# First stage of a decoder step in column parts, with the pool half of a projection ahead of the layer norm and a first query of one token tile

### What does this kernel compute?

```
z = rmsnorm(h, g_mix) @ w_in              # 512 pool columns, 512 val, 512 gate
ya = pool_mixer(z[..., :512])             # trailing means over 2/4/8/16 tokens minus the token, map per group
u  = val * sigmoid(gate)
y  = depthwise_conv(u, 31 taps) + b_dw    # causal, per channel
yb = silu(layernorm(y, ln_g, ln_b))
h  = h + concat(ya, yb) @ w_out
q  = rmsnorm(h, g_ffn) @ w_q              # 8 heads x 2 halves x 128
s  = q . sub_keys                         # 128 keys per half; top 16 of each half
eidx = 16 best of the 256 sums            # per token and head
h  = h + sum_k gate_k * gelu(h_n . u_tab[eidx_k]) * v_tab[eidx_k]     # rows of 4 KB
h  = h + (p @ w_ple_proj) * sigmoid(rmsnorm(h, g_ple) @ w_ple_gate)   # then the final rmsnorm
```

### What does the change do?

The diff does the following.

- The 544 columns are cut at 256 (parts of 256 and 288). The first product (now a gate group) begins when four tiles are transposed and two normalised, and the first 256 columns of channel group 0 are gated and convolved ahead of the other 256, in two sets of 31 taps.
- The order of the input products changes: each gate ahead of its val, pool groups between.
- Of the last channel group, the taps of prompt columns 384 to 511 (tile 3) run on GpSimd, with two instructions for a tap, after its last trailing means.
- The pool half of the output projection (four of the eight contraction chunks, for all eight output groups) runs as products of its own ahead of the layer norm; ScalarE copies them to SBUF and GpSimd adds them to the residual. After the layer norm only the other four chunks are left. The layer norm and what follows go part by part.
- In the expert stage the query of half 0 runs ahead of the token moments, and takes tile 0 alone; so do those of halves 1, 2 and 3. The other three tiles of these four halves are queries of their own, whose scores are held in a buffer and picked in blocks 6 and 7. The first two rankings then wait for picks of tile 0 alone, and twelve query units instead of eight run ahead of the loop. The sample's moments and folded copies move from the stage's start to blocks 18 and 19, and the loads of two gain vectors go from ScalarE's queue to SyncE's.

```diff
 TA = SA + TS
-NHA = 2
-HA = TA // NHA
-LASTA = SA - HA
+CUT = 256
...
 SAMPLE = slice(SA, TA)
-ORDER = (("val", 0), ("gate", 0), ("val", 1), ("gate", 1), ("pool", 0), ("val", 2), ("gate", 2), ("pool", 1),
-         ("val", 3), ("gate", 3), ("pool", 2), ("pool", 3))
+SPANS = (slice(0, CUT), slice(CUT, TA))
+ORDER = (("gate", 0), ("val", 0), ("pool", 0), ("gate", 1), ("val", 1), ("pool", 1), ("pool", 2), ("gate", 2),
+         ("val", 2), ("pool", 3), ("gate", 3), ("val", 3))
 W_RING = 4
 WQ_RING = 3
+SHARED = SA - P
 
...
+                    if k == 0:
+                        nc.gpsimd.tensor_scalar(u, src, tap[:, 0:1], tap[:, TAPS:TAPS + 1], ALU.mult, ALU.add).then_inc(share_conved, 1)
+                    else:
+                        chain.step(nc.gpsimd.tensor_scalar(scaled_src, src, tap[:, k:k + 1], None, ALU.mult))
+                        pool.wait_ge(share_conved, k)
+                        nc.gpsimd.tensor_tensor(u, u, scaled_src, ALU.add).then_inc(share_conved, 1)
+
+            def add_part(n):
+
+                pool.wait_ge(part_out, n + 1)
+                nc.gpsimd.tensor_tensor(M.hT[:, n, 0:TA], M.hT[:, n, 0:TA], part[:, n, :], ALU.add).then_inc(part_added, 1)
 
             pool.wait_ge(counted, MC)
             save(0)
             trailing_means(0, WINDOWS[0])
             save(1)
             trailing_means(1, WINDOWS[1])
+            trailing_means(2, WINDOWS[2])
             save(2)
-            trailing_means(2, WINDOWS[2])
+            trailing_means(3, WINDOWS[3])
             save(3)
-            trailing_means(3, WINDOWS[3])
+            share_of_taps()
+            for n in range(DC):
+                add_part(n)
 
         @block.scalar
...
             act.wait_ge(small_out, 2)
             for g, w in enumerate(WINDOWS):
...
-
-                    act.wait_ge(summed, c - 1)
-                nc.scalar.activation(lnsq[c % 2][:, :], mix[:, MC + c, :], ACT.Square).then_inc(squared, 1)
...
-                nc.scalar.activation(lnstd[:, th * HA:(th + 1) * HA], gate[:, th, 0:HA], ACT.Sqrt, bias=M.eps[:, 0:1]).then_inc(rooted, 1)
-            for c in range(MC):
-                act.wait_ge(normed, c + 1)
...
+
+                        act.wait_ge(summed, MC * th + c - 1)
+                    nc.scalar.activation(lnsq[c % 2][:, cols], mix[:, MC + c, cols], ACT.Square).then_inc(squared, 1)
+            for th, cols in enumerate(SPANS):
+                act.wait_ge(summed, MC * (th + 1))
+                nc.scalar.activation(lnstd[:, cols], gate_cols[:, cols], ACT.Sqrt, bias=M.eps[:, 0:1]).then_inc(rooted, 1)
+            for th, cols in enumerate(SPANS):
+                for c in range(MC):
+                    act.wait_ge(normed, MC * th + c + 1)
+                    nc.scalar.activation(mix[:, MC + c, cols], mix[:, MC + c, cols], ACT.Silu,
+                                         scale=M.vec[:, VEC["ln_g"] + c:VEC["ln_g"] + c + 1],
+                                         bias=M.vec[:, VEC["ln_b"] + c:VEC["ln_b"] + c + 1]).then_inc(silued, 1)
+            nc.scalar.activation(std[:, n_all + 1:n_all + 2], M.eps[:, :], ACT.Sqrt)
+            for th, cols in enumerate(SPANS):
+                for n in range(DC):
+                    act.wait_ge(added, DC * th + n + 1)
+                    if n >= 2:
+
+                        act.wait_ge(totalled, DC * th + n)
+                    nc.scalar.activation(osq[n % 2][:, cols], M.hT[:, n, cols], ACT.Square).then_inc(squared, 1)
...
                 pe.wait_ge(w_in[n % W_RING], 16 * (n // W_RING + 1))
-                for th in range(NHA):
-                    for c in range(DC):
...
-                last.then_inc(w_used, 1)
+                for c in range(DC):
...
+            pe.wait_ge(x_out, n_tiles)
+            pe.wait_ge(x_made, 2)
+            product(0, gate_cols, 0).then_inc(opened, 1)
...
+            pe.wait_ge(x_out, n_all)
+            product(1, val_cols, 0).then_inc(opened, 1)
...
+            product(0, gate_cols, 1).then_inc(w_used, 1)
+            product(1, val_cols, 1).then_inc(w_used, 1)
             for n, (kind, i) in enumerate(ORDER):
+                if n < 2:
+                    continue
...
+                elif kind == "gate":
+
+                    pe.wait_ge(sigmoid, gate_count(i - 1))
+                    product(n, gate_cols, 0)
+                    product(n, gate_cols, 1).then_inc(w_used, 1)
...
+                    pe.wait_ge(gated, gate_count(i - 1))
+                    product(n, val_cols, 0)
+                    product(n, val_cols, 1).then_inc(w_used, 1)
...
+            pe.wait_ge(wp_in, 16)
+            pe.wait_ge(half_out, 2 * MC)
+            for g in range(MC):
+                pe.wait_ge(windowed, g + 1)
+                for th, cols in enumerate(SPANS):
+                    if g > 0:
+
+                        pe.wait_ge(map_out, 2 * (g - 1) + th + 1)
+                    nc.tensor.matmul(small[:, th, 0:cols.stop - cols.start], M.wp[:, g, :], mix[:, g, cols],
+                                     start=True, stop=True).then_inc(mapped, 1)
...
+            pe.wait_ge(map_out, 2 * MC)
+            pe.wait_ge(w_used, len(ORDER))
+            for n in range(DC):
+                pe.wait_ge(out_in[n // W_RING], 16 * W_RING)
+                if n >= 2:
+
+                    pe.wait_ge(part_out, n - 1)
+                for cols in SPANS:
+                    for k in range(MC):
+                        last = nc.tensor.matmul(results[n % 2][:, cols], w_out[n][:, k, :], mix[:, k, cols], start=(k == 0), stop=(k == MC - 1))
+                last.then_inc(parted, 1)
+            pe.wait_ge(part_out, DC)
+            pe.wait_ge(saved, 2 * MC)
             for j, (src, at, n) in enumerate(jobs):
-
-                pe.wait_ge(half_out, NHA * MC)
-                if j >= 1:
-                    pe.wait_ge(saved, 2 * MC)
                 if j >= 2:
+
                     pe.wait_ge(rows_copied, j - 1)
                 for c in range(MC):
                     last = nc.tensor.transpose(small[0:n, j % 2, c * P:(c + 1) * P], src[:, c, at:at + n], M.ident[:, :])
                 last.then_inc(rows_turned, 1)
-            pe.wait_ge(wp_in, 16)
+            pe.wait_ge(gated, gate_count(MC - 1))
+            for c in range(MC - 1):
+                pe.wait_ge(conved, c + 1)
+                for cols in SPANS:
+                    nc.tensor.matmul(val_cols[:, cols], M.mean_c[:, :], mix[:, MC + c, cols], start=(c == 0), stop=False)
+            pe.wait_ge(conved, MC)
+            nc.tensor.matmul(val_cols[:, SPANS[0]], M.mean_c[:, :], mix[:, DC - 1, SPANS[0]], start=False, stop=True).then_inc(meaned, 1)
+            pe.wait_ge(share_conved, TAPS)
+            nc.tensor.matmul(val_cols[:, SPANS[1]], M.mean_c[:, :], mix[:, DC - 1, SPANS[1]], start=False, stop=True).then_inc(meaned, 1)
+            for th, cols in enumerate(SPANS):
+                for c in range(MC):
+                    pe.wait_ge(squared, n_all + MC * th + c + 1)
+                    nc.tensor.matmul(gate_cols[:, cols], M.mean_c[:, :], lnsq[c % 2][:, cols],
+                                     start=(c == 0), stop=(c == MC - 1)).then_inc(summed, 1)
             pe.wait_ge(rows_copied, len(jobs))
-
-            def pooled_map(g):
-                pe.wait_ge(windowed, g + 1)
-                for th in range(NHA):
-                    if NHA * g + th >= 2:
-
-                        pe.wait_ge(map_out, NHA * g + th - 1)
-                    nc.tensor.matmul(small[:, (NHA * g + th) % 2, 0:HA], M.wp[:, g, :], mix[:, g, th * HA:(th + 1) * HA],
-                                     start=True, stop=True).then_inc(mapped, 1)
-
-            pe.wait_ge(gated, MC)
-            for c in range(MC):
-                pooled_map(c)
-                pe.wait_ge(conved, c + 1)
-                for th in range(NHA):
-                    last = nc.tensor.matmul(val[:, th, 0:HA], M.mean_c[:, :], mix[:, MC + c, th * HA:(th + 1) * HA],
-                                            start=(c == 0), stop=(c == MC - 1))
-            last.then_inc(meaned, 1)
-            pe.wait_ge(keys_out, 4)
-            pe.wait_ge(map_out, NHA * MC)
-            for n in range(2):
-                pe.wait_ge(out_in[n // W_RING], 16 * W_RING)
-                project(n, range(0, MC))
-            for c in range(MC):
-                pe.wait_ge(squared, n_all + c + 1)
-                for th in range(NHA):
-                    last = nc.tensor.matmul(gate[:, th, 0:HA], M.mean_c[:, :], lnsq[c % 2][:, th * HA:(th + 1) * HA],
-                                            start=(c == 0), stop=(c == MC - 1))
-                last.then_inc(summed, 1)
-            for n in range(2):
-                project(n, range(MC, DC))
-            pe.wait_ge(centred, MC)
-            pe.wait_ge(rooted, n_all + NHA)
-            for n in range(2, DC):
-                pe.wait_ge(out_in[n // W_RING], 16 * W_RING)
-                if n >= 4:
-
-                    pe.wait_ge(added, n - 3)
-                project(n, range(0, DC))
```

(171 more changed lines are left out.)

302 lines of the change are left out of this document (143 added, 159 removed).

### What did one profiled run look like?

How to read it: one execution, slowest core, us unless ns; L and a number is a source line. 1 busy time by engine, 2 the same in 40 slices (tenths; PEclk the granted TensorE clock), 3 DMA queues, 4 the chain that set the end, 5 groups by cost and what they waited for, 6 DMA issues and landing times.

```text
span 3192.2 us, 25517 instructions
## 1 busy us (share of the span) xinstructions
PE 2747.8 (86%) x6953; PEld 1260.4 (39%) x6953; DVE 2215.6 (69%) x5454; ACT 826.1 (26%) x1971; POOL 2048.0 (64%) x2169
## 2 busy tenths in 40 slices
PE   7787899999789988888888887788988998778878
PEld 5663444444334434434444432333433343333322
DVE  6936878788876656777777766666667777666553
ACT  2122333332222232222222222323322222222212
POOL 0301666766776677676666766777777777776772
PEclk8988999999999999999999999999999999999999
DMA  4304999999999999999999999999999999999995
GB/s 121 95 0 158 361 400 396 401 389 388 407 406 404 397 405 406 404 402 403 396 398 403 401 401 403 405 402 408 403 399 409 404 409 409 408 409 389 408 409 191
DMA packets 388081, 1165.81 MB, mean 365 GB/s; under 512 B 35769, under 2 KB 113161, under 8 KB 387941
## 3 DMA queue, kind: packets, MB, share of 16 engines
q0 software_dynamic: 304128, 1107.43, 87.9%
q1 hardware_dynamic: 82992, 54.87, 5.7%
q10 hardware_dynamic: 821, 1.87, 0.2%
HBM read 1158.88 MB, written 5.15 MB: 365 GB/s over the span
## 4 chain that ended last, share of the span: by engine, by line
PE 28%; DMA 28%; DVE 16%; POOL 13%; issue 6%; ACT 1%; DVEq 0%; ACTq 0%; POOLq 0%
DMA ex_u_row<-in_u_tab_dram,ex_eidx 21%; PE ex_acc L1445 19%; POOL ex_v_row L902 7%; POOL ex_u_row L902 6%; DVE ex_u_row L1556 5%; DMA ex_v_row<-in_v_tab_dram,ex_eidx 5%; PE ex_q L1183 3%; PE ex_q L1234 1%; DMA ex_u_row<-in_u_tab_dram,ex_few_idx 1%; PE ex_s L1296 1%; PE ex_s L1316 1%; PE ex_q L1296 1%; PE ex_q L1316 1%; DVE ex_same L1499 1%; DVE ex_same L1495 1%
## 5 line engine op out<-in xcount | busy, mean ns | idle before, releaser
L1445 PE MATMUL ex_acc<-ex_v_row,ex_diag 128*128 128x512 f32 (+1 forms) x4176 | 1982.8, 618 | 363.3 <-DMA ex_v_row<-in_v_tab_dram,ex_eidx 197.1
L1556 DVE CUSTOM_DVE_ANT_0 ex_u_row<-ex_u_row,ex_xn 128x1024 f32<-128x1024 f32 x1056 | 1270.3, 1217 | 754.8 <-DMA ex_u_row<-in_u_tab_dram,ex_eidx 717.2
L1445 PEld LDWEIGHTS ex_acc<-ex_v_row,ex_diag 128*128 128x128 f32 (+1 forms) x4176 | 774.9, 194 | 1477.9 <-issue 1200.2
L902 POOL DMA_INDIRECT ex_v_row<-in_v_tab_dram,ex_eidx x1024 | 973.4, 951 | 486.5 <-PE ex_acc L1445 248.2
L902 POOL DMA_INDIRECT ex_u_row<-in_u_tab_dram,ex_eidx x1024 | 976.1, 953 | 471.7 <-issue 268.5
L1011 ACT ACTIVATE ex_diag<-m_ident,ex_coef 128x128 f32<-128x128 f32 x1024 | 342.1, 392 | 549.2 <-PE ex_acc L1445 313.4
L1183 PE MATMUL ex_q<-m_mix,m_wq 128*128 128x160 f32 (+2 forms) x768 | 238.2, 464 | 0.0
L1099 ACT ACTIVATE ex_hact<-ex_hdot 128x16 f32<-128x16 f32 x66 | 14.2, 216 | 759.2 <-DVE ex_hdot L1556 759.1
L1183 PEld LDWEIGHTS ex_q<-m_mix,m_wq 128*128 128x128 f32 x768 | 134.6, 192 | 103.7 <-issue 74.0
L948 ACT ACTIVATE ex_score<-ex_s,ex_rstd 128x128 f32<-128x128 f32 (+1 forms) x144 | 42.1, 364 | 239.0 <-DVE ex_lists L1475 123.0
L614 DVE SCALAR_TENSOR_TENSOR fr_mix<-fr_ufull,m_taps,fr_mix 128x512 f32<-128x512 f32 x116 | 93.7, 808 | 3.7
(11 more groups left out here) (318 smaller groups left out, 1876.5 us busy)
## 6 DMA issues: line engine op xcount, KB each, us to landing
m_wq<-in_w_q_dram SPq DMA_DIRECT2D x32, 512.0 KB, 15.3
ex_u_row<-in_u_tab_dram,ex_eidx POOLq DMA_INDIRECT x1024, 11.0
ex_v_row<-in_v_tab_dram,ex_eidx POOLq DMA_INDIRECT x1024, 11.0
fr_w<-in_w_in_dram SPq DMA_DIRECT2D x12, 512.0 KB, 3.9
m_wq<-in_w_in_dram SPq DMA_DIRECT2D x12, 512.0 KB, 15.3
m_wq<-in_w_out_dram SPq DMA_DIRECT2D x8, 512.0 KB, 15.2
m_mix<-in_w_ple_gate_dram SPq DMA_DIRECT2D x8, 512.0 KB, 14.5
out_y_prompt_dram<-m_wq SPq DMA_DIRECT2D x7, 512.0 KB, 6.6
```

What stands on the lines that cost most here:

```text
L902: pool.indirect_dma_start(out=row[:, :], out_offset=None, in_=table, in_offset=bass.IndirectOffsetOnAxis(ap=picks(b)[:, k:k + 1], axis=0)) ...
L1445: last = nc.tensor.matmul(acc[0:rows(t), half, :], diag[:, tensor_sums(n) % DIAGS, 0:rows(t)], v_row[n % V_RING][:, half * HALF_D:(half + ...
L1556: nc.vector.tensor_tensor_reduce(out=u_row[n % U_RING][:, :], in0=u_row[n % U_RING][:, :], in1=xn[:, :], scale=1.0, scalar=0.0, op0=ALU.mu ...
```

### How long did it take before?

| what | us |
|---|---|
| median of 3 runs (lowest to highest) | 3191.64 (3190.82 to 3194.22) |
| profiled execution, its own time | 3193.97 |
| its span | 3192.2 |
| first gating of a convolution input begins | 44.17 |
| last tap of the convolution begins | 164.24 |
| expert stage begins | 243.11 |
| first gather is issued | 274.50 |

### Did it help?

New time over old: 0.9911, so faster.

| | us |
|---|---|
| before, median (lowest to highest) | 3191.48 (3190.82 to 3194.22) |
| changed, median (lowest to highest) | 3164.09 (3161.75 to 3164.29) |
| ratio, with its 95% interval | 0.9911 (0.9894 to 0.9928) |
| span of the profiled execution, before and after | 3192.2 and 3162.3 |

The change makes the kernel 27.4 us faster (3191.48 less 3164.09). The prediction had 50 us, and its range ended at 3162. The two spans differ by 29.9 us; the profiled execution of before, 3193.97 us, is one of its slower ones.

A forecast was written before the change was run, and what follows sets the result against it. The prediction took the gathers to end the kernel (DMA share 1.02 at 402 GB/s in the body), so an earlier stream moves the end. It summed 38 + 12 = 50 us sooner, giving 3142 us, range 3124 to 3162.

The forecast's parts named there:

- 38 from the first stage: First stage: it should end near 205 us instead of 243, so 38 us sooner.
- its larger gain: After the convolution: layer norm reaches the projection after about 10 us instead of 21; projection takes 30 us instead of 54.
- the shorter layer norm: Layer norm by column parts: it reaches the output projection after about 10 us instead of 21.
- That the gain carries through to the end: Whole kernel: it ends when its gathers end, so bringing their stream forward moves the end by about as much.
- when GpSimd's taps end: Last channel group: 61 chained GpSimd instructions take 27 to 46 us from about 130 us, ending the convolution near 163.
- the prediction's other terms: VectorE's convolution until 165 us: first taps 12 us sooner, about 8 back for splitting group 0, about 4 more saved.
- The low end of the estimate: GpSimd's share of the taps: 27 us, at 0.44 us per instruction for 128 columns.
- The rival, 1.5 us for each instruction: GpSimd's taps beside VectorE: share lasts 90 us instead of 33, layer norm 57 us later, about 3199 us; slower: 0.02.
- the stage's tail: First stage after the convolution: from its end near 163 us to the stage's end near 205 us.
- 12 us from tile 0 alone: Expert stage's start: first gather at about 19 us instead of 31, loop of blocks some 12 us sooner.

### Why was the prediction wrong?

The direction was right and the size was not: 50 us were forecast, 38 from the first stage and 12 from the expert stage, and 27.4 came (3191.48 to 3164.09).

**What made the kernel faster.** The output projection sums eight chunks for each of eight output groups, and four chunks (the pool half) need nothing of the convolution or the layer norm. Before, these four ran inside the layer norm for two groups and behind it for six. Now they run for all groups while VectorE still convolves. TensorE has no other work there: with the pool half put back it stood idle for 13.8 and 17.5 us in that stretch. The time from the last tap to the expert stage fell from 78 us (165.0 to 243.1) to 44.5 us (170.9 to 215.4). In that kernel, which has the pool half of all eight groups behind the layer norm and all else of the change, the time was 3191.43 us, which is the time of before (ratio 0.9996, interval 0.9986 to 1.0005). The pool half ahead of the layer norm is thus the main cause: it is worth 27.3 us (3191.43 less 3164.09), and all else nets to nothing. The prediction named this as part of its larger gain.

The prediction put the shorter layer norm down to its column parts alone. In the kernel before, the pool half of two groups stood in TensorE's order ahead of the layer norm's sums of squares, and ScalarE waited 8.33 us for the first of these:

```profile
167.02 5.93 PE L443 MATMUL fr_extra<-fr_mix,fr_wout 128*128 128x272 f32 x16
...
177.64 0.66 ACT L377 ACTIVATE fr_lnsq<-fr_mix 128x544 f32<-128x544 f32 x1 [8.33 <-PE fr_gate L530]
```

No run separates this from the column parts.

**That the gain carries through to the end.** The prediction held that the gathers set the end and that a stream begun sooner moves it by as much. The lead is the time by which the changed kernel is ahead of the kernel before at the same block. From block 10 on it is 27 to 29 us, and 27.4 us came out. So the lead did carry through; that it is the gathers that set the pace was not tested by itself.

**Step that failed: when GpSimd's taps end.** GpSimd takes a quarter of the columns (128 of 512) of the last channel group's 31 taps. The prediction took this share to last 33 us and to end near 163 us, 2 us before the old end of the convolution. It lasted 39.5 us and ended at 170.9 us, 6 us behind the old end. VectorE was done at 155.0 us, near the 157 us that the prediction's other terms give (165, less 12, more 8, less 4). A product for one tap of 128 columns took 0.91 us while VectorE's taps ran and 0.60 us afterwards, the sum 0.45 us in both. With the distance between them, a tap cost 1.42 us and then 1.12 us (start to start: 153.86 less 152.43, and 169.79 less 168.67). The low end of the estimate had priced every instruction, the product too, by one addition of 0.44 us. The rival, 1.5 us for each instruction, did not come either. With all taps on VectorE the kernel took 3157.22 us, so the share is 7 us slower than none: it removed work from an engine that then waited 15 us for it.

The Trainium skill, GPSIMD Engine Reference, section Engine selection, puts an elementwise operation with two inputs at about twice VectorE's time on GpSimd. The trace goes further for this use: 1.12 us a tap for 128 columns, beside 0.52 us for 256 columns on VectorE (15.59 us for 30 taps), where one instruction makes product and sum:

```profile
29.09 15.59 DVE L668 SCALAR_TENSOR_TENSOR fr_mix<-fr_ufull,m_taps,fr_mix 128x256 f32<-128x256 f32 x30
```

The Trainium skill, SBUF — State Buffer, section Who interferes with whom, says that a VectorE instruction with two inputs in SBUF contends with a GpSimd instruction that reads SBUF. The trace agrees in part: the product slowed from 0.60 to 0.91 us beside such taps and the sum did not.

**Step that failed: the stage's tail, in a small term.** From the last tap to the expert stage 42 us were forecast (163 to 205) and 44.5 came. The layer norm reached the projection after 11.4 us (10 forecast), and the projection took 31.2 us (30 forecast). With the share, the first stage brought 28 us instead of 38.

**Step that failed: 12 us from tile 0 alone.** In the changed expert stage the first query takes one tile of 128 tokens (tile 0) instead of four, and the prediction held that this starts the first gather, and with it the loop of blocks, 12 us sooner in the stage. The first gather did come 14 us sooner. But it is not what lets the loop run. Block 0 picks the indices of two more query units between its dot products, and the second of these picks needs the scores of the tenth unit. TensorE works through its units in a row, with those of the other three tiles among them. The second pick after, and the same pick before:

```profile
280.72 0.88 DVE L1563 MAX8 ex_lists<-ex_score 128x8 f32<-128x128 f32 x4 [0.82 <-ACT ex_score L1050]
...
313.47 0.87 DVE L1461 MAX8 ex_lists<-ex_score 128x8 f32<-128x128 f32 x4
```

It began 65.3 us into the stage (280.72 less 215.43) instead of 70.4 us (313.47 less 243.11). That is 5 us, not 12.

**A term that the prediction left out.** The picks of tiles 1 to 3 of the first four halves did not vanish; they went from ahead of the loop into blocks 6 and 7. From 580 to 640 us, most of it block 7, VectorE was busy 57 of 60 us, and the lead fell from 32.6 us at block 3 to 24.7 at block 7 and recovered to 27.3 at block 10. With the same picks spread over blocks 2 to 5 the lead was still 33.8 us at block 10 and the time 3160.12 us, although this kernel's runs (3156.44 to 3163.57) overlap with those of the changed kernel (3161.75 to 3164.29). With the whole expert stage of before behind the new first stage nothing was lost there either (29.2 us at block 3, 28.5 at block 10), and the kernel took 3165.36 us, 1.3 us more than the changed kernel, though its first gather came 13.2 us later. So the stage's change earns 5 us and gives 5 back.

**The sum, mended.** 28 us from the first stage, 5 by the end of block 0, and 5 lost in blocks 4 to 10 leave a lead of 27 to 28 us, as the 27.4 us measured.

**Left open.** Which wait let 2.7 us of the lead come back between blocks 7 and 10 was not followed, and whether a smaller share of columns on GpSimd would end with VectorE was not tried. Nor was the order of TensorE's waits: the first column part (columns 0 to 255) needs none of GpSimd's columns (384 to 511), yet its sums of squares stand behind the wait for them, so that its layer norm stood through the same 15 us.

### What carries over to other kernels?

Of a sum behind a long serial phase, the terms that do not need that phase belong ahead of it, in the idle time of their engine; here half a projection moved so was worth 27 us of 3191. When a share of a chain goes to a second engine, cost every instruction of a step there beside the first engine's work, and compare when both end: the later one is what counts. The first transfer of a stream is not its start: follow what lets the loop go on, and when work is put off, look at the engine's load in the place it is put to.
